# Hybrid attention layer on 8 cores: 64x64 quadrant matmuls for group A, held-back x slices, two V tile stores among the x splits, the output weight's second low half on VectorE, and a new order behind key tile 7

### What is the reference?

```python
h = rms_norm(x, norm_gain)
qa, ka, va, ga, qb, kb, vb, gb, fb = jnp.split(h @ w_in, SPLITS, axis=-1)
# A: 8 query heads, 2 key heads; a query chunk of 64 reads its own and the previous key chunk
scores = jnp.einsum('bcqkgd,bcskd->bckgqs', qc, kb) / math.sqrt(HEAD_DIM) + bias
m = jnp.maximum(jnp.max(scores, axis=-1), sink)
p = jnp.exp(scores - m[..., None])
p = p / (jnp.sum(p, axis=-1) + jnp.exp(sink - m))[..., None]
ya = jnp.einsum('bckgqs,bcskd->bcqkgd', p, vb)
# B: causal over all 1024 keys, with the cumulative log forget gate c
s = q_t @ k_s / sqrt(D) + c_t - c_s        # s <= t
yb = softmax(s) @ v
y = jnp.concatenate([ya * silu(ga), yb * silu(gb)], axis=-1)
x = x + y @ w_out
```

### What does the change do?

Loading: the queue that issues the loads waits for weight slice k-2 before it issues x slice k of the first half, for k = 2, 3 and 4. The stores of V tiles 0 and 1 out of PSUM, on ScalarE and VectorE, move from behind the eight splits of x's second half to places ahead of splits 6 and 7.

Group A: the turned queries are stored whole by one ScalarE instruction (`qa_T`) in place of four into a zeroed block-diagonal tile, and the zeroing on GpSimd goes. The eight 128x128 score matmuls become sixteen of 64x64 stationary; the eight 128x128 transposes of the probabilities become sixteen of a 64-row half each. VectorE and TensorE wait for all eight units where they waited for four and four. The sinks are laid out anew, on the host too.

Output weight: all low parts of WO1 are made by VectorE. The order behind key tile 7 is new on TensorE, ScalarE and VectorE.

```diff
+V_HELD = 4
...
-        pT_a = place("pT_a", [P, NH, P], F32, r_kv + 4096)
-        qa_diag = place("qa_diag", [P, NP, 2, P], F32, r_kv + 8192)
+        pT_a = place("pT_a", [P, 2, NH, CHUNK], F32, r_kv + 4096)
+        qa_T = place("qa_T", [P, NP, P], F32, r_kv + 8192)
...
 # loads (sync engine)
                 else:
+                    if 2 <= k <= V_HELD:
+                        sp.wait_ge(s_wv[k - 2], 16)
                     load_x(k, 0)
                 sp.dma_start(vf_raw[:, k, :], w_vf[:, k, :]).then_inc(s_wv[k], 16)
...
 # GpSimd
-            pool.wait_ge(s_proj, proj_no("SM"))
-            nc.gpsimd.memset(qa_diag[:, :, :, :], 0.0).then_inc(s_qaz, 1)
...
-            for pair in range(4):
-                ks = slice(2 * pair, 2 * pair + 2)
-                pool.wait_ge(s_whi, split_no("WO1", pair))
-                nc.gpsimd.tensor_tensor(w_lo[0][:, ks, :], w_raw[:, ks, :], f32(w_hi[0][:, ks, :]),
-                                        ALU.subtract).then_inc(s_wolo[1], 1)
...
 # ScalarE
-                    act.wait_ge(s_qaz, 1)
-                    for r in range(2):
-                        for u in range(2):
-                            last = nc.scalar.activation(qa_diag[half_rows(r), :, u, half_rows(r)],
-                                                        src[half_rows(r), :, half_rows(u)], ACT.Copy,
-                                                        scale=G_a[half_rows(r)])
-                    last.then_inc(s_turned, 1)
+                    nc.scalar.activation(qa_T[:, :, :], src, ACT.Copy, scale=G_a).then_inc(s_turned, 1)
...
             for k in range(NK):
+                if k >= 6:
+                    store_v(k - 6)
                 split_x_hi(k, 1)
...
-            store_turned("K6")
             split_hi("WO0", [3])
             root("K7")
+            store_turned("K6")
...
             exp_scores(0)
+            store_turned("K7")
             exp_scores(1)
             exp_scores(2)
-            store_turned("K7")
             store_probs(0)
             exp_scores(3)
-            store_y_hi(0)
...
             store_probs(3)
+            store_y_hi(0)
...
 # VectorE
             for k in range(NK):
+                if k >= 6:
+                    store_v(k - 6)
                 split_x_lo(k, 1)
...
-            split_out_lo("WO0", [0])
-            bias_scores(2)
-            split_out_lo("WO0", [1])
-            bias_scores(3)
-            split_out_lo("WO0", [2])
+            split_out_lo("WO0", range(3))
             sum_squares("K7")
             split_out_lo("WO0", [3])
             scaled("K7")
...
+            bias_scores(2)
+            scale_gate(0)
+            bias_scores(3)
+            for m in range(1, NP):
                 scale_gate(m)
             bias_scores(4)
             bias_scores(5)
+            split_out_lo("WO1", range(2))
+            store_y_lo(0)
             store_probs(4)
             bias_scores(6)
             bias_scores(7)
-            store_probs(5)
             set_gates(1, "GB", gate_b)
             for m in range(NP, NH):
                 scale_gate(m)
             store_weighed(4)
+            split_out_lo("WO1", [2])
+            store_y_lo(1)
+            store_probs(5)
+            split_out_lo("WO1", [3])
+            store_weighed(5)
             store_probs(6)
-            store_y_lo(1)
-            store_weighed(5)
+            store_y_lo(2)
             store_probs(7)
-            store_y_lo(2)
...
 # TensorE
-                mm = nc.tensor.matmul(ps[:, 6 + n // 4, cols_n], qa_diag[:, p, u, :], kTa[:, u, :],
-                                      start=True, stop=True)
-                if n % 4 == 3:
-                    mm.then_inc(s_Sa, 1)
+                for r in range(2):
+                    mm = nc.tensor.matmul(ps[half_rows(r ^ u), 6 + u, cols_n], qa_T[half_rows(r), p, half_rows(u)],
+                                          kTa[half_rows(r), u, :], start=True, stop=True)
+            mm.then_inc(s_Sa, 1)
...
-            for b in range(2):
-                pe.wait_ge(s_Ea, 4 * b + 4)
-                for n in range(4 * b, 4 * b + 4):
-                    p, u, cols_n = unit_a(n)
-                    last = turn(ps[:, 6 + b, cols_n], prob_a[:, p, u, :])
-                last.then_inc(s_PTa, 1)
+            pe.wait_ge(s_Ea, NH)
+            for n in range(NH):
+                for r in range(2):
+                    mm = nc.tensor.transpose(ps[:, 6 + r, n * CHUNK:(n + 1) * CHUNK], prob_a[half_rows(r), n // 2, n % 2, :],
+                                             ident[half_rows(r), half_rows(r)])
...
+            def middle_scores():
+                scores(2)
                 turn_normed("K7")
+
+            def low_units():
                 turn_probs(0)
+                scores(4)
+                turn_probs(1)
+                weigh(0)
+                turn_probs(2)
+                turn_probs(3)
+                weigh(1)
 
             scores(0)
-            keys(7, {4: lambda: scores(2)})
-            turn_normed("K6")
-            own("GB", {6: turn_K7_and_first_probs})
...
-            turn_probs(3)
+            keys(7)
+            own("GB", {2: lambda: turn_normed("K6"), 4: middle_scores, 6: low_units})
+            weigh(2)
+            turn_probs(4)
             scores(6)
-            turn_probs(4)
-            weigh(2)
+            turn_probs(5)
             weigh(3)
-            turn_probs(5)
             weigh(4)
-            out_part(0)
-            out_part(1)
-            turn_gate(1)
+            for p in range(NP):
+                out_part(p)
+                turn_gate(p + 1)
+            weigh(5)
             turn_probs(6)
-            out_part(2)
-            weigh(5)
-            turn_gate(2)
+            out_part(4)
             turn_probs(7)
-            out_part(3)
-            turn_gate(3)
             weigh(6)
-            turn_gate(4)
-            out_part(4)
+            out_part(5)
             weigh(7)
-            for k in range(5, NK):
-                out_part(k)
+            out_part(6)
+            out_part(7)
```

More of the change, by code:

```diff
@@ L64 @@
 NX = NT + 3
-C_GAIN, C_QK, C_SINK, C_BF, C_POS, C_FIRST, C_TILE, N_SMALL = 0, 8, 12, 16, 24, 26, 27, 51
+C_GAIN, C_QK, C_SINK, C_BF, C_POS, C_FIRST, C_TILE, N_SMALL = 0, 8, 12, 20, 28, 30, 31, 55
 W_V = HALF + NH
@@ L172, in hybrid_layer @@
         ss, rt, rs = columns(NH), columns(NH), columns(NH)
-        no_sink = columns(NP)
+        no_sink = columns(2 * NP)
         mx_a, den_a, es_a, rd_a = (columns(NH) for _ in range(4))
@@ L216, in hybrid_layer @@
         s_f, s_fa = sem("f_by_dve"), sem("f_by_act")
-        s_qaz = sem("qa_zeroed")
         s_z, s_vr = sem("forget_args_set"), sem("first_values_scaled")
@@ L279, in unit_a @@
         def unit_a(n):
-            return n // 2, n % 2, slice(n % 4 * P, (n % 4 + 1) * P)
+            return n // 2, n % 2, slice(n // 2 * P, (n // 2 + 1) * P)
         def is_high(m):
@@ L375, in _ @@
                     window = bass.AP(tensor=toep_dram.tensor, offset=r * TOEP, ap=[[1, CHUNK], [2 * TOEP, NP], [1, P]])
-                    sp.dma_start(prob_a[half_rows(r), :, u, :], window).then_inc(s_spread, 16)
+                    sp.dma_start(prob_a[half_rows(r ^ u), :, u, :], window).then_inc(s_spread, 16)
             sp.wait_ge(s_crow, 1)
@@ L588, in _ @@
             for t in range(4):
-                store_v(t)
+                if t >= 2:
+                    store_v(t)
                 square_x(2 * t, 1)
@@ L658, in _ @@
             act.wait_ge(s_PTa, 1)
-            nc.scalar.copy(pT_a[:, 0:4, :].rearrange("p n c -> p (n c)"), ps[:, 6, :]).then_inc(s_pca, 1)
+            nc.scalar.copy(pT_a[:, 0, :, :].rearrange("p n c -> p (n c)"), ps[:, 6, :]).then_inc(s_pca, 1)
             root("K4")
@@ L734, in _ @@
             tanh(1, "GB", sig_b)
+            store_probs(5)
             exp_scores(6)
             exp_scores(7)
-            store_probs(5)
             split_hi("WO1", [3])
             store_gate_T(1)
-            store_probs(6)
+            store_gate_T(2)
             store_y_hi(1)
-            store_gate_T(2)
-            store_probs(7)
-            store_y_hi(2)
             store_gate_T(3)
             store_gate_T(4)
+            store_y_hi(2)
+            store_probs(6)
+            store_probs(7)
             store_y_hi(3)
@@ L831, in split_out_lo @@
                     nc.vector.tensor_tensor(w_lo[s][:, ks, :], w_raw[:, ks, :], f32(w_hi[s][:, ks, :]),
-                                            ALU.subtract).then_inc(s_wolo[0], 1)
+                                            ALU.subtract).then_inc(s_wolo[int(chunk[2])], 1)
             def sum_squares(name):
@@ L888, in _ @@
             for k in range(NK):
+                if k >= 6:
+                    store_v(k - 6)
                 split_x_lo(k, 1)
-            for t in range(4):
-                store_v(t)
+            store_v(2)
+            store_v(3)
             add_squares(0)
@@ L902, in _ @@
```

(81 more changed lines are left out.)

### Where does the old version spend its time?

How to read it: one execution, slowest core, us unless ns; L and a number is a source line. 1 busy time by engine, 2 the same in 40 slices (tenths; PEclk the granted TensorE clock), 3 DMA queues, 4 the chain that set the end, 5 groups by cost and what they waited for, 6 DMA issues and landing times.

```text
span 177.4 us, 3264 instructions; the slowest of 8 cores (175.6 to 177.4 us)
## 1 busy us (share of the span) xinstructions
PE 166.8 (94%) x1250; PEld 143.7 (81%) x1250; DVE 118.0 (66%) x223; ACT 108.2 (61%) x196; POOL 36.6 (21%) x29
## 2 busy tenths in 40 slices
PE   7469999999999999999999999999999999997990
PEld 7469999899999889888878888887866855786880
DVE  0258548989979962795887884995169844796122
ACT  3359579950096748644779799575055999973100
POOL 2820000009900000100000010645024009550000
PEclk9999999999999999999999999999999999999999
DMA  4899999991005267019458973399940770400003
GB/s 74 146 316 263 205 306 266 315 351 75 4 4 171 66 220 257 0 57 344 135 190 268 243 260 145 138 242 320 267 130 4 224 240 9 122 0 4 0 4 120
DMA packets 12591, 28.84 MB, mean 163 GB/s; under 512 B 1336, under 2 KB 4128, under 8 KB 11296
## 3 DMA queue, kind: packets, MB, share of 16 engines
q1 hardware_dynamic: 12576, 28.64, 54.0%
HBM read 28.07 MB, written 0.56 MB: 161 GB/s over the span
## 4 chain that ended last, share of the span: by engine, by line
PE 84%; DMA 5%; DVE 3%; issue 3%; SPq 1%; ACT 0%; DVEq 0%
PE ps L1163 25%; PE ps L1112 15%; PE ps L1114 15%; PE ps L1113 15%; PE ps L1108 5%; DMA vf_raw<-w_vf_in 5%; PE ps L1304 3%; PE ps L1366 3%; PE ps L1257 1%; PE ps L1176 1%; PE ps L1336 1%; DVE prob_high L1022 1%; DVE small L1052 1%; DVE w_raw L1103 1%; PE ps L1280 1%
## 5 line engine op out<-in xcount | busy, mean ns | idle before, releaser
L496 ACT CAST w_hi<-w_raw 128x1024 fp32r<-128x1024 f32 (+1 forms) x32 | 30.9, 992 | 15.9 <-DVE x_sq L818 9.1
L1163 PE MATMUL ps<-vf_hi,hT_hi 128*128 128x256 f32 (+1 forms) x128 | 35.5, 285 | 3.7 <-ACT vf_hi L462 2.3
L1163 PE MATMUL ps<-vf_lo,hT_hi 128*128 128x256 f32 (+1 forms) x128 | 35.2, 283 | 0.4 <-DVE vf_lo L876 0.4
L1163 PE MATMUL ps<-vf_hi,hT_lo 128*128 128x256 f32 (+1 forms) x128 | 35.2, 283 | 0.0
L824 DVE TENSOR_TENSOR w_lo<-w_raw,w_hi 128x1024 fp32r<-128x1024 f32 (+1 forms) x24 | 27.9, 1203 | 7.4 <-ACT w_hi L496 7.4
L1163 PEld LDWEIGHTS ps<-vf_hi,hT_hi 128*128 128x128 f32 x128 | 23.7, 188 | 4.3 <-ACT vf_hi L462 2.5
L1112 PE MATMUL ps<-w_hi,hT_hi 128*128 128x512 f32 x64 | 25.8, 403 | 0.0
L1114 PE MATMUL ps<-w_hi,hT_lo 128*128 128x512 f32 x64 | 25.0, 391 | 0.0
L1113 PE MATMUL ps<-w_lo,hT_hi 128*128 128x512 f32 x64 | 25.0, 390 | 0.0
L1163 PEld LDWEIGHTS ps<-vf_lo,hT_hi 128*128 128x128 f32 x128 | 23.7, 188 | 0.6 <-DVE vf_lo L876 0.6
L1163 PEld LDWEIGHTS ps<-vf_hi,hT_lo 128*128 128x128 f32 x128 | 23.7, 188 | 0.0
(11 more groups left out here) (161 smaller groups left out, 325.8 us busy)
## 6 DMA issues: line engine op xcount, KB each, us to landing
w_raw<-w_main_in SPq DMA_DIRECT2D x10, 1024.0 KB, 6.8
w_raw<-w_out_in SPq DMA_DIRECT2D x4, 1024.0 KB, 9.0
xs<-xT_in SPq DMA_DIRECT2D x15, 256.0 KB, 8.9
vf_raw<-w_vf_in SPq DMA_DIRECT2D x8, 260.0 KB, 8.5
h_spare<-c_rows_dram SPq DMA_DIRECT2D x8, 256.0 KB, 10.7
kv_raw<-xqT_in SPq DMA_DIRECT2D x2, 512.0 KB, 13.3
w_raw<-w_sm_in SPq DMA_DIRECT2D x2, 512.0 KB, 4.6
h_spare<-c_rows_dram SPq DMA_DIRECT2D x8, 128.0 KB, 8.7
```

Source lines behind the costliest of these rows:

```text
L496: nc.scalar.copy(w_hi[SLOT[chunk]][:, ks, 0:c], w_raw[:, ks, 0:c]).then_inc(s_whi, 1)
L1163: mm = nc.tensor.matmul(dst, (hT_hi, hT_hi, hT_lo)[term][:, t, k, :], (vf_hi, vf_lo, vf_hi)[term][:, k, cols_v], start=(k == 0 and term == ...
```

### What were the times without the change?

| | before |
|---|---|
| time, median of 3 runs | 178.97 us (178.75 to 179.24) |
| profiled execution, its own time | 179.15 us |
| its span, slowest core (all cores 175.6 to 177.4) | 177.4 us |
| TensorE matmul busy | 166.8 us (94%) |
| VectorE busy | 118.0 us (66%) |
| ScalarE busy | 108.2 us (61%) |
| GpSimd busy | 36.6 us (21%) |
| TensorE in the chain of work that ended last | 84% |
| low parts of two weight slices, 128x1024: VectorE, mean | 1203 ns |
| the same on GpSimd, mean | 2382 ns |
| granted TensorE clock, mean per core | 0.986 to 1.000 |

### Faster or slower?

The kernel now needs 0.72% less time.

The changed kernel takes 178.19 us in the median of 18 runs (177.21 to 179.68), against 179.31 us for the kernel before, also in 18. The ratio is 0.9928, with a 95% interval of 0.9907 to 0.9949: faster by 0.7%, or 1.3 us (1.1 us between the medians), about half of the forecast 2.4 us. The profiled execution itself took 177.21 us.

The account below looks back on a forecast made before the run. The prediction took TensorE, 94% busy, to bound the kernel. Its savings of 0.5 + 0.3 + 0.8 + 0.2 + 0.6 = 2.4 us gave 176.5 us, with a range of 175.3 to 178.2.

Parts of the forecast that it names:

- holding x slices back: Head: holding x slices 2 to 4 leaves queues to the first two weight slices; 0.5 us of TensorE's 1.05 us wait returns.
- earlier V stores: Head: making the first V stores earlier takes away TensorE's 0.33 us wait at 33.43 us; counted as 0.3 us.
- group A's quadrant scores: Group A: eight full score matmuls cost 1.79 us, sixteen quadrant ones about 1.0 us; 0.8 us saved.
- its transposes: Group A: turning the probabilities costs 0.87 us, sixteen half-row transposes 0.69 us; 0.2 us saved.
- the tail: From group B on: with GpSimd silent, the 2.16 us gate instruction and TensorE's 0.90 us idle before unit 5 go; 0.6 us.
- the risk of VectorE's four new splits of 1.20 us: Tail: 4.8 us of splits delay output parts and last units by 2.5 to 3 us; about 179.8 us; slower: chance 0.06.
- The premise: Whole kernel: TensorE bounds it, 94% busy, 84% of the last-ending chain; savings ahead of the tail arrive nearly whole.

### Why was the prediction right in direction and wrong in size?

The prediction summed five savings on TensorE's path to 2.4 us: 0.5 from holding x slices back, 0.3 from earlier V stores, 0.8 from group A's quadrant scores, 0.2 from its transposes and 0.6 from the tail. (178.97 less 2.4 is 176.6; it said 176.5.) The kernel got 1.3 us faster (0.9928 of before, 0.9907 to 0.9949), and its median of 178.19 us lies at the very edge of the stated range. That it lies inside owes something to luck: a tail that gave more than twice its term covered for held slices that cost time.

**The main cause of the gain is the tail.** From group B's first scores to the end of the span it fell from 48.0 to 46.55 us in the median of the cores, 1.45 us and not 0.6. The mechanism was named rightly: VectorE lost 2.16 us to a gate instruction worth 0.35 us while GpSimd split weights. With GpSimd's splits put back into the new order, that instruction took 2.29 us, ended 0.15 us behind GpSimd's, and TensorE's stretch from the first output part to its last matmul grew from 16.81 to 17.65 us (18.09 before the change). GpSimd's silence is 0.84 us of the gain, the new order of instructions the other 0.57. By "SBUF — State Buffer" of the Trainium skill, section "Who interferes with whom", VectorE and GpSimd share a pair of SBUF ports as an exclusive lock, and an instruction of VectorE with two SBUF inputs blocks against one of GpSimd that reads SBUF; the trace agrees, 2.29 us against 0.35. The size was off for two reasons. I set the risk of VectorE's four new splits of 1.20 us against the 0.90 us of wait, but they ran where TensorE did not wait for VectorE, and no TensorE wait names them. And the new order had no term in the sum.

**The step that failed outright is the held slices.** I read that TensorE waited 1.05 us for the second weight slice's low part, and counted 0.5 us back. The slice did come 1.2 us earlier, and the wait for it fell by 0.39 us in the mean of the cores. But the prediction looked at the load that was brought forward and put what the hold does to the loads behind it at nothing, without a reason: with few loads out, the cores moved 163 to 234 GB/s between 8 and 12 us instead of 275 to 341, and the eighth weight slice came 2.4 us later. TensorE's waits between 17 and 35 us grew by 0.36 us in the mean, and the slowest core idled 1.54 us ahead of V tile 4. On one chip the whole change took 178.94 us and the change without the hold 177.36 us (0.9954 and 0.9867 of before, with intervals that overlap by 0.0015, so the size of 1.6 us is not sharp). The average core lost only 0.3 us to the hold; the slowest lost 1.3 us, and the metric is the slowest core. The hold spreads the cores: 4.8 us between fastest and slowest with it, 2.5 us without. That each core's pace now depends on when its first slice lands fits the one trace that was read for it, in which the three cores with the earliest first slice were the fastest; no run tests it.

**Earlier V stores, 0.3 us**: borne out by the traces, its size not settled by times. Before the change TensorE waited ahead of V tile 4 on four of eight cores, up to 0.92 us and 0.25 in the mean of all. With early stores and no hold no wait shows there on any of 16 cores in two traces. With slices held and the stores back behind the splits, it waited 0.9 to 4.3 us. Without the hold the stores were worth 0.9 us between medians, with intervals that overlap.

**Group A, 1.0 us forecast, 0.6 measured.** The two durations were priced well: 1.79 to 1.03 us and 0.87 to 0.65. What was left out is the change of mode: the first full-array matmul behind quadrant ones took 0.43 us, against 0.23 behind full ones, and this is paid twice. It takes a quarter of the scores' gain and nearly all of the transposes'. The kernel before already showed it, 0.43 us behind group B's first quadrant scores. "TensorEngine Tiling (Array Packing)" of the Trainium skill, section "Key Properties", says that a change of tiling mode drains the engine; the trace agrees, at 0.20 us for going into the mode and back. Ends of matmuls are modelled in the profile, so which of the two ways costs it stays open.

**The premise held in the main.** TensorE stayed 95% busy. With loads and V stores as before, group A and the tail alone gave 1.6 us on the metric (0.9896, 0.9821 to 0.9971) and 2.1 us on the average core, of about 2.0 in the traces.

### What carries over to other kernels?

Holding back a load to hurry another shortened one wait here and lowered the rate at which the next ones came; look at the last slice of the burst as well as at the first, and at the slowest core of several traces rather than at one. A GpSimd instruction beside a VectorE one can cost VectorE its whole length, 2.16 us for 0.35 us of work here. VectorE was busy for 61 to 63% of the tail, so it could take over GpSimd's work at no cost that shows. Small quadrant matmuls between full ones should be priced with the 0.2 us of the change of mode, and batched.

### What did the runs show of the hardware?

- With the loads of x slices 2 to 4 waiting for weight slices, a core moved 163 to 234 GB/s between 8 and 12 us, in four traces; with them all issued, 275 to 341 in the kernel before and 217 to 362 in the four traces of the changed kernel without the hold.
- Some cores fell to the lower clock level (1.2 GHz) early on: granted 0.57 between 8 and 12 us on core 1 before, and 0.65 on core 3 after, where it lasted into 12 to 16 us (0.92). TensorE had run its short warm-up and then waited for the first weight slice, 2.25 and 1.57 us; core 3 before waited 2.32 us and kept the clock. In the other traces two or three cores do this between 8 and 16 us without held slices and two to six with them, so it needs no held slices. In the 18 executions of the changed kernel, the cores with a mean granted clock below 0.992 over the span had spans of 175.6 us in the mean (37 of them), the others 174.3 (107).
- VectorE's instruction waited for the whole of GpSimd's that had started 0.25 us ahead of it: 128x128, 0.35 us when undisturbed, took 2.29 us beside GpSimd's 2.39 us, and 2.15 to 2.16 us on all eight cores of the kernel before.
- TensorE's first full-array matmul of 512 columns behind quadrant ones took 0.43 us, behind full-array ones 0.23 to 0.24.
